# Expert weight chunks by whole expert instead of by half of a pair's rows

**Profiler page.** The page is one execution under the profiler, slowest core; times in us unless marked ns, Lnnn a source line. Parts: engine busy times, 40 slices in busy tenths (PEclk is TensorE's granted clock), DMA queues, the critical chain, the costliest instruction groups (busy, mean ns, idle before and its releaser), DMA issues.

```text
span 794.5 us, 12289 instructions
## 1 busy us (share of the span) xinstructions
PE 747.5 (94%) x5284; PEld 423.1 (53%) x5284; DVE 220.3 (28%) x529; ACT 200.3 (25%) x388; POOL 21.4 (3%) x30
## 2 busy tenths in 40 slices
PE   5999998979999999999789999999799999999996
PEld 4855865864444434443268567668643444344431
DVE  3157736032110101010330766541420110011003
ACT  4144347240110110011131542662310100110010
POOL 0001000000000000001000010000000000000010
PEclk9999999989999999999989999999899999999999
DMA  9846242965999999999894372348579999999994
GB/s 376 359 175 231 93 176 99 388 271 217 420 420 420 422 422 415 419 419 420 347 431 190 132 257 93 123 167 362 212 300 421 418 422 421 420 417 421 420 418 188
DMA packets 34011, 253.07 MB, mean 319 GB/s; under 512 B 3253, under 2 KB 3381, under 8 KB 7088
## 3 DMA queue, kind: packets, MB, share of 16 engines
q1 hardware_dynamic: 29280, 239.21, 73.4%
q0 software_dynamic: 4256, 12.04, 4.1%
q10 hardware_dynamic: 432, 1.19, 0.4%
HBM read 247.74 MB, written 12.58 MB: 328 GB/s over the span
## 4 chain that ended last, share of the span: by engine, by line
PE 77%; DMA 13%; DVE 5%; ACT 4%; issue 1%; SPq 0%; ACTq 0%; DVEq 0%
PE banks L926 21%; PE banks L953 13%; DMA ring<-in_w_exp_down_dram 12%; PE banks L575 11%; PE banks L567 9%; PE banks L878 7%; PE banks L705 7%; PE banks L625 2%; DMA ring<-in_mixer_weights_dram 1%; PE banks L968 1%; ACT att_buf L1145 1%; PE banks L726 1%; PE banks L936 1%; PE banks L685 1%; PE banks L647 1%
## 5 line engine op out<-in xcount | busy, mean ns | idle before, releaser
L953 PE MATMUL banks<-ring,work 128*64 128x512 f32 x512 | 117.7, 611 | 8.2 <-DMA ring<-in_w_exp_down_dram 7.3
L575 PE MATMUL banks<-ring,work 128*128 128x512 f32 (+2 forms) x320 | 114.2, 513 | 0.0
L926 PE MATMUL banks<-ring,work 128*64 128x512 f32 x512 | 111.6, 594 | 0.9 <-issue 0.9
L575 PEld LDWEIGHTS banks<-ring,work 128*128 128x128 f32 x320 | 60.1, 190 | 46.4 <-issue 42.0
L926 PE MATMUL banks<-att_buf,work 128*64 128x512 f32 x384 | 84.2, 595 | 0.0
L567 PE MATMUL banks<-work,ring 128*128 128x256 f32 x320 | 75.3, 395 | 2.9 <-DMA ring<-in_mixer_weights_dram 1.6
L953 PEld LDWEIGHTS banks<-ring,work 128*64 128x64 f32 x512 | 35.9, 140 | 77.5 <-issue 65.0
L878 PEld LDWEIGHTS banks<-work,n_buf 128*128 128x128 f32 x512 | 63.6, 200 | 25.0 <-issue 22.7
L878 PE MATMUL banks<-work,n_buf 128*128 128x128 f32 x512 | 71.8, 292 | 2.1 <-DVE work L1474 2.1
L926 PEld LDWEIGHTS banks<-ring,work 128*64 128x64 f32 x512 | 36.3, 137 | 70.3 <-issue 69.6
L567 PEld LDWEIGHTS banks<-work,ring 128*128 128x128 f32 x320 | 62.9, 199 | 12.5 <-ACT work L1024 1.9
(11 more groups left out here) (215 smaller groups left out, 586.2 us busy)
## 6 DMA issues: line engine op xcount, KB each, us to landing
ring<-in_w_exp_down_dram SPq DMA_DIRECT2D x32, 2048.0 KB, 16.3
ring<-in_mixer_weights_dram SPq DMA_DIRECT2D x16, 2048.0 KB, 13.8
ring<-in_w_exp_up_dram SPq DMA_DIRECT2D x16, 2048.0 KB, 17.4
att_buf<-in_w_exp_gate_dram SPq DMA_DIRECT2D x16, 2048.0 KB, 18.0
ring<-in_w_exp_gate_dram SPq DMA_DIRECT2D x16, 2048.0 KB, 14.7
att_buf<-in_w_exp_up_dram SPq DMA_DIRECT2D x8, 2048.0 KB, 19.0
work<-in_w_exp_up_dram SPq DMA_DIRECT2D x8, 2048.0 KB, 22.1
y_rows<-in_consts_dram POOLq DMA_DIRECT2D x8, 512.0 KB, 6.4
```

The costliest lines, as they stand in the source:

```text
L575: last = mm(banks[:, bank, i * n:(i + 1) * n], h_t[:, c, t * P:(t + 1) * P], w[:, c, f0:f0 + n], start=c == 0, stop=c == KC - 1)
L926: last = mm(banks[r0:r0 + SLOTS, bank, :], xg[:, row, r0:r0 + SLOTS], w[:, e, c, :], start=j % 2 == 0 and c == 0, stop=j % 2 == 1 and c == ...
L953: last = mm(banks[r0:r0 + SLOTS, 5 + nh, :], hid_t[:, row, r0:r0 + SLOTS], w[:, e, c, nh * 512:(nh + 1) * 512], start=row == 0, stop=row = ...
```

**Old kernel.**

| | before |
|---|---|
| time, median of 3 | 795.73 us |
| time of the profiled execution | 796.27 us |
| its span | 794.5 us |
| TensorE matmul busy | 747.5 us (94%) |
| VectorE busy | 220.3 us (28%) |
| ScalarE busy | 200.3 us (25%) |
| bytes moved by DMA | 253.07 MB, mean 319 GB/s |
| TensorE's waits for `w_exp_down` loads (L953) | 7.3 us, 4 times |

**Task.**

```python
comb = jnp.sum(jax.nn.one_hot(e_ids, 16) * w_sel[..., None], axis=1)
y = jnp.zeros_like(t)                            # t: 256 x 1024
for e in range(16):
    he = jax.nn.silu(t @ w_g[e]) * (t @ w_u[e])  # w_g, w_u: 1024 x 512
    y = y + comb[:, e:e + 1] * (he @ w_d[e])     # w_d: 512 x 1024
```

**Change tried.** A chunk held one half of the rows of both experts of a pair (two runs of 8 KB in each partition). Now it holds one expert's whole matrix (one run of 16 KB in each partition): chunk 0 is the gate matrix of expert 0, chunk 1 that of expert 1, and so on. TensorE still alternates between the two experts matmul by matmul, so it waits for both chunks at the start of each phase and frees both at its end. The down chunks of a layer's last pair are still loaded and used by halves.

```diff
+HALF_ELEMS = 2048
...
+                def load_last_down(hf):
+
+                    src = a["w_exp_down"][l, EXPERTS - 2:EXPERTS].rearrange("e (p c) n -> p e (c n)", p=P)
+                    dst = expert_chunk(1, EXTRA + hf).rearrange("p (e n) -> p e n", e=2)
+                    sp.dma_start(dst, src[:, :, hf * HALF_ELEMS:(hf + 1) * HALF_ELEMS]).then_inc(s_slot[EXTRA + hf], 16)
+
                 def load_expert(pair, k, j):
 
-                    name, hf = EXPERT_CHUNKS[j]
-                    w = a[name][l][bass.ds((pair % PAIRS) * 2, 2)]
-                    run = RING_ELEMS // 2
-                    src = w.rearrange("e (p c) n -> p e (c n)", p=P)[:, :, hf * run:(hf + 1) * run]
-                    dst = expert_chunk(k, j, run)[:, :, 0]
+                    name, e = EXPERT_CHUNKS[j]
+                    src = a[name][l][bass.ds((pair % PAIRS) * 2 + e, 1)].rearrange("e (p c) n -> p (e c n)", p=P)
+                    dst = expert_chunk(k, j)
...
-                    load_expert(PAIRS - 1, 1, j)
+                    load_last_down(j - EXTRA)
...
                     for kind, bank in ((0, 3), (1, 4)):
-                        for j in (2 * kind, 2 * kind + 1):
-                            if kind == 0:
-                                pe.wait_ge(m_xg.sem, m_xg.at(it, j + 1))
-                            expert_chunk_in(j)
-                            w = expert_chunk(k, j, FF)
-                            for c in range(4):
-                                for e in range(2):
-                                    r0 = e * SLOTS
-                                    row = EXPERT_CHUNKS[j][1] * 4 + c
-                                    last = mm(banks[r0:r0 + SLOTS, bank, :], xg[:, row, r0:r0 + SLOTS], w[:, e, c, :],
-                                              start=j % 2 == 0 and c == 0, stop=j % 2 == 1 and c == 3,
-                                              tile_position=(0, r0), skip_group_check=True)
-                            m_free.by(last)
+                        for e in range(2):
+                            expert_chunk_in(2 * kind + e)
+                        w = [expert_chunk(k, 2 * kind + e).rearrange("p (c n) -> p c n", n=FF) for e in range(2)]
+                        for c in range(KC):
+                            if kind == 0 and c % 4 == 0:
+                                pe.wait_ge(m_xg.sem, m_xg.at(it, c // 4 + 1))
+                            for e in range(2):
+                                r0 = e * SLOTS
+                                last = mm(banks[r0:r0 + SLOTS, bank, :], xg[:, c, r0:r0 + SLOTS], w[e][:, c, :],
+                                          start=c == 0, stop=c == KC - 1, tile_position=(0, r0), skip_group_check=True)
+                                if c == KC - 1:
+                                    m_free.by(last)
...
+                    if last_pair:
+                        for j in (4, 5):
+                            expert_chunk_in(j)
+                            w = expert_chunk(k, j).rearrange("p (e c n) -> p e c n", e=2, n=D_MODEL)
+                            for c in range(2):
+                                for nh in range(2):
+                                    for e in range(2):
+                                        last = down((j - 4) * 2 + c, nh, e, w[:, e, c])
+                            m_free.by(last)
+                    else:
+                        for j in (4, 5):
+                            expert_chunk_in(j)
+                        w = [expert_chunk(k, j).rearrange("p (c n) -> p c n", n=D_MODEL) for j in (4, 5)]
+                        for row in range(FC):
+                            for nh in range(2):
+                                for e in range(2):
+                                    last = down(row, nh, e, w[e][:, row])
+                                    if row == FC - 1 and nh == 1:
+                                        m_free.by(last)
```

More of the change, by code:

```diff
@@ L413, in slot_in, with expert_chunk @@
             engine.wait_ge(s_slot[j], 16 * ((half if j < EXTRA else base) + ATT_LOADS[j] * l + loads))
-        def expert_chunk(k, j, n):
+        def expert_chunk(k, j):
             buf, start = ring, j * RING_ELEMS
@@ L419, in expert_chunk @@
                 buf, start = (att_buf, start) if j < EXTRA - 1 else (work, RT_END)
-            return buf[:, start:start + RING_ELEMS].rearrange("p (e c n) -> p e c n", e=2, n=n)
+            return buf[:, start:start + RING_ELEMS]
         wo_bank = (6, 7, 2, 3)
@@ L944, in expert_pair, with down @@
                     pe.wait_ge(m_htc.sem, m_htc.at(it, 1))
[L945 to L948, removed]
+                    def down(row, nh, e, w):
+                        r0 = e * SLOTS
+                        return mm(banks[r0:r0 + SLOTS, 5 + nh, :], hid_t[:, row, r0:r0 + SLOTS], w[:, nh * 512:(nh + 1) * 512],
+                                  start=row == 0, stop=row == FC - 1, tile_position=(0, r0), skip_group_check=True)
+                    if last_pair:
[12 more added lines that the diff above has]
+                        for row in range(FC):
                             for nh in range(2):
                                 for e in range(2):
[L951 to L956, removed]
+                                    last = down(row, nh, e, w[e][:, row])
+                                    if row == FC - 1 and nh == 1:
+                                        m_free.by(last)
                     if not last_pair:
```

**Predicted.** TensorE and the weight stream were taken as both at their limit, the stream slower once started. Late start, faster rate and early waits left TensorE 1.4 us later a layer, 2.8 us over two: 798.5 us, range 791 to 806.

**Effect.** Run time went up by 2.4%.

The kernel after takes 814.10 us (median of 4 runs, 813.02 to 815.62), against 793.86 us for the kernel before beside it (4 runs). The ratio is 1.0237, with a 95% interval of 1.0202 to 1.0272: slower by 2.4%. The profiled execution took 815.62 us, with a span of 813.8 us against 794.5.

A forecast was written before the change was run, and what follows sets the result against it.

The forecast's parts named there:

- The sum: Over two layers: the kernel 2.8 us slower, from TensorE reaching each stage's last down chunk 1.4 us after the old start.
- the last chunk's landing: End of the expert stage: last down chunk lands at 388.4 + 3.6 - 5 = 387.0, before TensorE comes at 389.8.
- TensorE's delay at the fourth pair: Fourth pair's down phase: a wait of 5.3 us in place of 0.96, so TensorE is 4.3 us late.
- The late first free: Start of the expert stage: first chunk freed after 32 matmuls instead of 16, so the stream starts about 3.6 us later.
- Early waiting: Down phases need both chunks at their start; in the fourth pair they land at 284.3, TensorE wants them at 279.0.
- The longer runs: Weight stream: 16 KB runs 3% faster, worth about 2.9 us by the fourth pair's down, 5 us by stage's end.

**Why the prediction was wrong.**

The prediction was 798.5 us, within 1% of before, with a range of 791 to 806; the kernel took 814.10 us, 2.4% more than before. The sum went the right way, 2.8 us slower, and was too small by a factor of seven.

**The main cause.** The down chunks of all pairs share two slots, so the next pair's down load can be issued only when this pair's down phase gives a slot back, and SyncE's in-order queue holds every later load behind it. With whole-expert chunks that phase waits for both chunks and frees both at its end. So TensorE stalls longer there, and the load behind it goes out later. In layer 0 the fifth pair's down load went out at 297.12 us instead of 282.71, and the weight stream, which had run without a gap, stood idle for 8.8 us. TensorE paid for that at the end of the stage, with a wait of 3.26 us for an up chunk of the last pair, on top of its waits in the third and fourth pair. With the change made for the down chunks alone the kernel took 815.92 us (ratio 1.0253), and with it made for the gate and up chunks alone 797.23 us (1.0010). With the whole change and only SyncE's order altered, so that gate loads no longer stand behind the down loads, the second idle stretch was gone and the kernel took 803.98 us (1.0102): about half of the loss was gone.

**The 14.4 us between 282.71 and 297.12, from rows.** TensorE was ready later at the fourth pair's down phase by 1.2 us, because the whole stage began later (its gate matmuls began at 185.36 instead of 184.13; why was not traced), and by 2.0 us of a wait in the third pair; it waited 4.8 us; the phase then gave back its first slot after 32 matmuls instead of 16 (3.4 us), and they ran 2.9 us slower than at full speed. The sum is 14.3.

**The step that failed.** The prediction let the stream, once started, run on by itself: it put the last chunk's landing at the old landing plus a late start minus the faster rate, and took TensorE's delay at the fourth pair (4.3 us) as something that only TensorE carries. It has a way back: TensorE's lateness there is the stream's next late issue. How near that was is seen in the trace of after: the stream ran dry at about 293.8 us (its share is 0.94 up to 294). The issue of before, at 282.71, would have been 11 us ahead of that moment; 297.12 is 3.3 us behind it.

The delay itself was sized too small as well, at 4.3 us. TensorE began its fifth down phase 9.8 us later than before. Its timelines, before and after:

```profile
305.95 7.09 PE L953 MATMUL banks<-ring,work 128*64 128x512 f32 x32
...
315.77 7.09 PE L952 MATMUL banks<-ring,work 128*64 128x512 f32 x32
```

Without the 1.2 us of the later stage that is some 8.7: the third pair's wait (2.0), the growth of the fourth pair's (4.78 in place of 0.96) and its slower matmuls (2.9). Before, TensorE came to the layer's last down chunk at 385.5 us, waited for it until 388.4 and then ran 1.9 us slower than at full speed. An estimate from these rows: 385.5 + 8.7 is 5.8 us behind 388.4, and less the 1.9 some 4 us a layer are lost with no idle stream at all. That is about what was left with SyncE's order altered (803.98 against 795.78 us over two layers), though that kernel still had the first idle stretch.

**The late first free.** This was read rightly and weighed wrongly. The first issue of the stage did move, from 187.82 to 192.40 us (3.4 us of it the later free, the rest a later stage), and so did the landing of the fourth pair's down chunks: 283.6 + 4.6 - 1.3 for the faster rate is 286.9, and the phase began at 287.10. But with the change made for gate and up chunks alone the stream starts late too (191.22 us) and nothing measurable is lost, and with it made for the down chunks alone it starts on time (187.95) and all of the loss is there.

**Early waiting.** The prediction's wait of 5.3 us in the fourth pair was close to the 4.78 measured in layer 0, and that was luck in part: the chunks landed at about 287.1 us instead of the forecast 284.3, and TensorE came for them at 282.3 instead of 279.0, so two misses of about 3 us cancelled. In layer 1 the same wait was 2.54 us. The prediction missed the third pair's waits, 2.01 us in layer 0 and 2.32 in layer 1. In the kernel before, with its halves of 8 KB runs, both chunks of a phase awaited at its start alone gave 802.95 us (1.0065), and both freed at its end alone 811.33 us (1.0201, interval 1.0140 to 1.0261). Of the two shifts the late free was the dear one.

**The clock.** No term was there for it. After the wait of 4.78 us in the fourth pair the granted clock was 0.50, the level of 1.2 GHz, in each microsecond from 287 to 293 us, and then 2.4 GHz again (the 0.62 of the stretch from 290 to 294 us is a mean of the two levels). The phase's 32 matmuls took 10.01 us instead of 7.09. Over the kernel matmul busy time grew 6.2 us, a third of the loss. The Trainium skill's page "TensorE: Matmul & The Clock Gate", section "What's actually happening", says that a gate lets only some of the clock pulses through to the array, and that how many is set by how busy the array has been of late. The trace agrees in kind: the lower level stands right behind the wait, and 1.00 in the four microseconds from 294 us on.

**The longer runs.** They were put at 3% of rate, from a 6 us window of mixer loads at 434 GB/s. Over the 44 us from 240 to 284 us they brought 427 against 421 GB/s, 1.4%; with both shifts and runs of 8 KB it was 422 in the same stretch. That is the right sign, less than half of the size, and too little to fill the holes. By its own 3% the prediction would also have had some 6 us up to the layer's last chunk, where it took 5; its sum does not depend on that, since TensorE was the later of the two there.

**What stays open.** How the loss divides between the first idle stretch (294 to 298 us) and the waits ahead of it was not separated; the 4 us a layer above are an estimate, not a run. Nor was the gain of the longer runs by itself resolved: with both chunks awaited at the start and freed at the end of a phase, but runs of 8 KB, the kernel took 818.97 us (1.0294, interval 1.0234 to 1.0355), which overlaps the change's interval.

**What to carry to other kernels.**

Where a buffer has no second copy, as the down chunks here, the grain in which it is freed can set the pace of every load behind it: ask of each load which signal lets it go, and what stands behind it in an in-order queue. A stall that the compute engine takes there is not a one-time cost. Follow it once around the loop, to the next issue and to how many chunks are still on their way, before calling the stream unaffected. Here a bandwidth gain of 1.4% from longer runs was worth far less than waiting for and freeing the down chunks by halves (without that the kernel took 2.5% longer), and for the gate and up chunks, which have two sets of buffers, the exchange came out even (1.0010 of the time before).

**What the runs showed of the hardware.**

Behind most of the longer waits for loads TensorE ran at its lower clock for some microseconds. 32 matmuls of 128x512 took 7.09 us, the time at full clock, after the wait of 2.01 us in the kernel after, 8.78 us after 2.32 us (its layer 1), 8.56 us after 4.74 us (the kernel before with both chunks awaited at the start of a phase), 10.01 us after 4.78 us and 8.46 us after 5.12 us (the change for the down chunks alone). Two waits that differ by 0.04 us had phases that differ by 1.45 us, and the longest wait had one of the shorter phases: the price of a stall could not be read from its length alone.

Doubling the runs of a 2 MB load from 8 to 16 KB, which took the hardware queue's packets from 29280 to 17504, raised the streaming rate by only 1.4% (421 to 427 GB/s).
